# Down and output projections computed in two column halves, on PSUM bank sets that alternate from phase to phase

### What does this kernel compute?

```python
def layer_forward(x, mixer, ...):                       # D_MODEL 1024, D_FF 2816, one layer
    x = x + 0.5 * rms_norm(swiglu(rms_norm(x, g0), f1_g, f1_u, f1_d), g1)      # phase F1
    h = rms_norm(x, g2)                                                        # phase M
    q, k, v, u, gv, ga, gb = split(h @ w_in)
    u, vn = gelu(u), layer_norm(gelu(gv))
    attn, gm = mixer(q, k, v, u, vn)          # window attention; block-triangular spatial gate
    merged = sigmoid(ga) * (attn @ w_ba) + sigmoid(gb) * (gm @ w_bg)
    x = x + rms_norm(merged @ w_o, g3)
    x = x + 0.5 * rms_norm(swiglu(rms_norm(x, g4), f2_g, f2_u, f2_d), g5)      # phase F2
    return x
```

### Which lines change?

PSUM banks are now named through `bank(k, b)`, which flips the two sets of four from one phase to the next. The down and output projections run over columns 0 to 511 for all four row blocks first, in the four banks that the next phase will use first, and then over columns 512 to 1023 in the other four. The squares and the gain multiplications go by halves of a block, 128x512 each, the first half as soon as that half's products are complete; each of the four blocks has a buffer of its own (`post_buf`, in space that the phase has done with), so that all multiplications stand ahead of the Newton steps. The two partial sums of squares are added by one small operation. The waits at the start of a projection are now per row block (`hT`) and per chunk (`act`, `mg`) in place of one for everything. The pieces of `w_down` are laid out by column half to match. The rest of the diff renames banks.

```diff
+
+
+def down_parts(j):
+
+    if j < 5:
+        return [(0, [4 * j + i for i in range(4)])]
+    if j == 5:
+        return [(0, [20, 21]), (1, [0, 1])]
+    return [(1, [2 + 4 * (j - 6) + i for i in range(4)])]
...
-        stmp2 = stmp[:, 0:2, :].rearrange("p a b -> p (a b)")
+        postM = bufABC[:, 8:24, :].rearrange("p a b -> p (a b)").bitcast(F32)
+        postD, postE = scr, ustg
+        pss = sb("pss", [128, 2, 4], F32)
...
-        def bank(b):
+        def bank(k, b):
+
+            b = b ^ (4 * (k % 2))
             return ps[:, b * 512:(b + 1) * 512]
 
-        def bankbf(b):
-            return ps[:, b * 512:(b + 1) * 512].bitcast(BF16)
+        def bankbf(k, b):
+            return bank(k, b).bitcast(BF16)
+
+        def bank2(k, b):
+            b = b ^ (4 * (k % 2))
+            return ps[:, b * 512:(b + 2) * 512]
+
+        def post_buf(k, tt):
+
+            if SCHED[k][0] == "M":
+                return postM[:, tt * 1024:(tt + 1) * 1024]
+            return (postD if tt < 2 else postE)[:, (tt % 2) * 1024:(tt % 2 + 1) * 1024]
...
-                return [(dst.rearrange("p (fc n) -> p fc n", fc=2),
-                         W[kind][j * 256:(j + 1) * 256, :].rearrange("(fc p) n -> p fc n", p=128))]
+                res, at = [], 0
+                for half, fcs in down_parts(j):
+                    r0, n = fcs[0] * 128, len(fcs)
+                    res.append((dst[:, at:at + n * 512].rearrange("p (fc n) -> p fc n", fc=n),
+                                W[kind][r0:r0 + n * 128, half * 512:(half + 1) * 512].rearrange("(fc p) n -> p fc n", p=128)))
+                    at += n * 512
+                return res
...
-                        if serial(k - 1) and b // 2 < ptl.ntt:
-                            w.wait_ge("ym", k - 1, b // 2)
-                        elif ahead(k - 1) and pk == "M":
-                            if b < 6:
-                                w.wait_ge("sgb", k - 1, b + 2)
-                            else:
-                                w.wait_ge("ucopy", k - 1, b)
-                    o = bankbf(b).rearrange("p (c t) -> p c t", c=8)
+                        if serial(k - 1):
+                            if tt < ptl.ntt:
+                                w.wait_ge("ym", k - 1, 0, tt)
+                        elif pk != "M":
+                            begin(k - 1, b)
+                        elif b < 6:
+                            w.wait_ge("sgb", k - 1, b + 2)
+                        else:
+                            w.wait_ge("ucopy", k - 1, b)
+                    o = bankbf(k - 1, b).rearrange("p (c t) -> p c t", c=8)
...
-                if k and b // 2 < SCHED[k - 1][1].ntt:
-                    w.wait_ge("ym", k - 1, b // 2)
+                if k and b % 4 < SCHED[k - 1][1].ntt:
+                    w.wait_ge("ym", k - 1, b // 4, b % 4)
...
-                        w.wait_ge("silu", k, 21)
-                        w.wait_ge("act", k, 21)
-                        if ahead(k):
-                            hT_ready(k + 1)
-                    for tt in range(tl.ntt):
-                        for half in range(2):
-                            for lc in range(2):
-                                ins = e.matmul(out=bank(tt * 2 + half)[:P, :], lhsT=act[:, 2 * j + lc, tt * 128:tt * 128 + P],
-                                               rhs=ring[:, sd, lc * 1024 + half * 512:lc * 1024 + (half + 1) * 512],
-                                               start=(j == 0 and lc == 0), stop=(j == 10 and lc == 1))
-                        if j == 10:
-                            ins.then_inc(S["down"], up("down", k, tt))
+                    at = 0
+                    for half, fcs in down_parts(j):
+                        for tt in range(tl.ntt):
+                            if half == 0 and j == 0:
+                                if ahead(k) and tt < SCHED[k + 1][1].ntt:
+                                    w.wait_ge("hT", k + 1, tt)
+                                else:
+                                    begin(k, 4 + tt)
+                            elif fcs[0] == 0:
+                                w.wait_ge("act" if tt % 2 else "silu", k, 20 + tt // 2)
+                            for i, fc in enumerate(fcs):
+                                w.wait_ge("act", k, fc)
+                                ins = e.matmul(out=bank(k, 4 - 4 * half + tt)[:P, :], lhsT=act[:, fc, tt * 128:tt * 128 + P],
+                                               rhs=ring[:, sd, at + i * 512:at + (i + 1) * 512],
+                                               start=(fc == 0), stop=(fc == 21))
+                            if fcs[-1] == 21:
+                                ins.then_inc(S["down"], up("down", k, half, tt))
+                        at += len(fcs) * 512
                     if j < 10:
                         ins.then_inc(S["dpiece"], up("dpiece", k, j))
...
                 if ahead(k):
                     prenorm(k + 1)
-                    hT_ready(k + 1)
-                else:
-                    w.wait_ge("sgb", k, 7)
-                    w.wait_ge("ucopy", k, 7)
-                w.wait_ge("mg", k, 7)
                 for j in range(4):
                     n, slot = slot_of(k, 29 + j)
                     half, j2 = j // 2, j % 2
                     w.wait_ge("ring%d" % slot, n)
                     for tt in range(tl.ntt):
+                        if j == 0:
+                            if ahead(k) and tt < SCHED[k + 1][1].ntt:
+                                w.wait_ge("hT", k + 1, tt)
+                            elif tt < 2:
+                                w.wait_ge("sgb", k, 6 + tt)
+                            else:
+                                w.wait_ge("ucopy", k, 4 + tt)
+                        elif j == 2:
+                            w.wait_ge("t2" if tt % 2 else "t1", k, 6 + tt // 2)
                         for kcl in range(4):
                             kc = j2 * 4 + kcl
-                            ins = e.matmul(out=bank(tt * 2 + half)[:P, :], lhsT=mT[:, kc, tt * 128:tt * 128 + P],
+                            w.wait_ge("mg", k, kc)
+                            ins = e.matmul(out=bank(k, 4 - 4 * half + tt)[:P, :], lhsT=mT[:, kc, tt * 128:tt * 128 + P],
                                            rhs=ring[:, slot, kcl * 512:(kcl + 1) * 512], start=(kc == 0), stop=(kc == 7))
-                        if j == 3:
-                            ins.then_inc(S["down"], up("down", k, tt))
-                    if j < 3:
+                        if j2:
+                            ins.then_inc(S["down"], up("down", k, half, tt))
+                    if not j2:
                         ins.then_inc(S["dpiece"], up("dpiece", k, j))
...
-            def post_sq(k, newest):
+            def post_sq(k):
+
                 tl = SCHED[k][1]
+                newest = ("post", k - 1) if k else ("pre", 0)
                 w.wait_ge("nw", newest, 0)
-                for tt in range(tl.ntt):
-                    w.wait_ge("down", k, tt)
-                    if tt:
-                        w.wait_ge("sqo", k, tt - 1)
-                    e.activation(out=junk[:tl.P, :], in_=ps[:tl.P, tt * 1024:(tt + 1) * 1024], func=AF.Square,
-                                 accum_out=ssq[:tl.P, tt:tt + 1]).then_inc(S["sqo"], up("sqo", k, tt))
+                for half in range(2):
+                    for tt in range(tl.ntt):
+                        w.wait_ge("down", k, half, tt)
+                        if tt or half:
+                            w.wait_ge("sqo", k, half - (tt == 0), tt - 1 if tt else tl.ntt - 1)
+                        e.activation(out=junk[:tl.P, 0:512], in_=bank(k, 4 - 4 * half + tt)[:tl.P, :], func=AF.Square,
+                                     accum_out=pss[:tl.P, half, tt:tt + 1]).then_inc(S["sqo"], up("sqo", k, half, tt))
...
-                T = [tmpA, stmp2]
-
-                def ymul(tt):
-                    w.wait_ge("sqo", k, tt)
-                    if tt >= 2:
-                        w.wait_ge("xd", k, tt - 2)
-                    e.tensor_tensor(out=T[tt % 2][:P, :], in0=ps[:P, tt * 1024:(tt + 1) * 1024], in1=gb[:P, gi, :],
-                                    op=ALU.mult).then_inc(S["ym"], up("ym", k, tt))
-
                 pool_done(k - 1)
-                for tt in range(min(2, n)):
-                    ymul(tt)
-                w.wait_ge("sqo", k, n - 1)
+                for half in range(2):
+                    cols = slice(half * 512, (half + 1) * 512)
+                    for tt in range(n):
+                        w.wait_ge("sqo", k, half, tt)
+                        e.tensor_tensor(out=post_buf(k, tt)[:P, cols], in0=bank(k, 4 - 4 * half + tt)[:P, :],
+                                        in1=gb[:P, gi, cols], op=ALU.mult).then_inc(S["ym"], up("ym", k, half, tt))
+                e.tensor_tensor(out=ssq[:P, 0:n], in0=pss[:P, 0, 0:n], in1=pss[:P, 1, 0:n], op=ALU.add).then_inc(
+                    S["nw"], up("nw", ("sum", k), 0))
```

(56 more changed lines are left out.)

51 lines of the change are left out of this document (25 added, 26 removed).

### What did one profiled run look like?

The page is one execution under the profiler, slowest core; times in us unless marked ns, Lnnn a source line. Parts: engine busy times, 40 slices in busy tenths (PEclk is TensorE's granted clock), DMA queues, the critical chain, the costliest instruction groups (busy, mean ns, idle before and its releaser), DMA issues.

```text
span 3896.7 us, 49721 instructions; the slowest of 8 cores (3868.8 to 3896.7 us)
## 1 busy us (share of the span) xinstructions
PE 3335.5 (86%) x17326; PEld 1539.7 (40%) x17326; DVE 1102.4 (28%) x2580; ACT 1015.2 (26%) x1638; POOL 521.3 (13%) x415
## 2 busy tenths in 40 slices
PE   0139976879999998999989998999899998999976
PEld 0124433334444443444444444444344444444433
DVE  0212223432323223322332223322332233232221
ACT  0012112422242125122432224212512243222320
POOL 1111000100021002200210012000220021002200
PEclk9759976789989999999999999999899999999888
DMA  9999999975524443444434442444244443444223
GB/s 152 144 206 192 196 209 197 149 206 194 179 76 130 141 144 121 130 146 140 142 110 139 146 173 87 130 141 151 106 129 145 141 141 115 140 141 158 88 92 103
DMA packets 244098, 562.18 MB, mean 144 GB/s; under 512 B 38944, under 2 KB 115088, under 8 KB 243856
## 3 DMA queue, kind: packets, MB, share of 16 engines
q1 hardware_dynamic: 140192, 472.97, 38.7%
q0 software_dynamic: 103664, 86.03, 15.6%
HBM read 593.61 MB, written 69.13 MB: 170 GB/s over the span
## 4 chain that ended last, share of the span: by engine, by line
PE 74%; issue 6%; DVE 6%; DMA 5%; ACT 4%; another core or an unknown queue 3%; POOL 1%; DVEq 0%; ACTq 0%; SPq 0%; POOLq 0%
PE ps L415 43%; PE ps L456 15%; PE ps L577 3%; PE ps L652 3%; PE ps L479 2%; PE ps L478 2%; DMA wsc<-f1u 2%; DMA ring<-wsc 2%; PE ps L480 2%; ACT tmpB L710 1%; ACT tmpB L693 1%; DMA wsc<-f1d 1%; PE ps L496 1%; PE ps L401 1%
## 5 line engine op out<-in xcount | busy, mean ns | idle before, releaser
L415 PE MATMUL ps<-hT,ring 128*128 128x512 bf16 (+1 forms) x8712 | 1808.6, 370 | 176.6 <-DVE bufABC L950 63.5
L415 PEld LDWEIGHTS ps<-hT,ring 128*128 128x128 bf16 x8712 | 810.6, 102 | 1128.9 <-issue 281.4
L456 PE MATMUL ps<-ring,bufABC 128*128 128x512 bf16 (+1 forms) x2904 | 643.2, 383 | 47.6 <-DMA ring<-wsc 24.2
L725 ACT ACTIVATE sgt<-ps 128x512 f32<-128x512 f32 (+1 forms) x396 | 219.0, 554 | 1112.8 <-PE ps L415 985.3
L950 DVE TENSOR_TENSOR bufABC<-ps,sgt 128x512 bf16<-128x512 f32 (+1 forms) x396 | 250.4, 639 | 836.2 <-PE ps L415 785.9
L456 PEld LDWEIGHTS ps<-ring,bufABC 128*128 128x128 bf16 (+1 forms) x2904 | 285.1, 99 | 404.7 <-issue 73.5
L710 ACT ACTIVATE tmpB<-ps 128x1024 bf16<-128x1024 f32 (+1 forms) x99 | 101.4, 1024 | 1065.7 <-PE ps L456 667.0
L879 DVE TENSOR_TENSOR tmpA<-ps,gb 128x1024 f32<-128x1024 f32 (+1 forms) x51 | 62.3, 1221 | 785.3 <-ACT tmpB L710 785.3
L1111 POOL TENSOR_SCALAR tmpA<-tmpA,rstd 128x1024 f32<-128x1024 f32 x20 | 22.4, 1119 | 1738.4 <-DVE tmpA L879 1738.4
L762 ACT ACTIVATE PT<-ps 128x512 bf16<-128x512 f32 (+2 forms) x268 | 149.4, 573 | 141.7 <-PE ps L480 141.4
L652 PE MATMUL ps<-ring,bufD 128*128 128x512 bf16 (+1 forms) x528 | 130.7, 414 | 31.8 <-DVE hT L864 29.2
(11 more groups left out here) (161 smaller groups left out, 2153.3 us busy)
## 6 DMA issues: line engine op xcount, KB each, us to landing
ring<-wsc SPq DMA_DIRECT2D x891, 512.0 KB, 4.0
xbuf<-xp POOLq DMA_DIRECT2D x8, 2048.0 KB, 8.9
yp<-xbuf POOLq DMA_DIRECT2D x32, 512.0 KB, 6.6
wsc<-win POOLq DMA_DIRECT2D x17, 512.0 KB, 72.1
wsc<-f1g POOLq DMA_DIRECT2D x11, 512.0 KB, 55.3
wsc<-f1u POOLq DMA_DIRECT2D x11, 512.0 KB, 62.6
wsc<-f1d POOLq DMA_DIRECT2D x11, 512.0 KB, 66.6
wsc<-f2g POOLq DMA_DIRECT2D x11, 512.0 KB, 68.8
```

Of the source, the lines that this page charges most:

```text
L415: ins = e.matmul(out=bank(b)[:, 0:NC], lhsT=ring[:, slot, kc * 256 + lc * 128:kc * 256 + (lc + 1) * 128], rhs=rhs[:, kc, 0:NC], start=(kc ...
L456: ins = e.matmul(out=bank(tt * 2 + half)[:P, :], lhsT=act[:, 2 * j + lc, tt * 128:tt * 128 + P], rhs=ring[:, sd, lc * 1024 + half * 512:lc ...
L725: e.activation(out=sgt[:, fc % 2, 0:NC], in_=bank((fc % 2) * 2)[:, 0:NC], func=AF.Silu).then_inc(S["silu"], up("silu", k, fc))
```

### How fast was the old version?

| what | value |
|---|---|
| time, median of 3 (lowest to highest) | 4083.54 us (3880.41 to 4431.45) |
| the profiled execution's own time | 3898.32 us |
| its span, slowest core (all cores 3868.8 to 3896.7) | 3896.7 us |
| TensorE (PE) matmuls busy | 3335.5 us, 86% of the span |
| VectorE (DVE) / ScalarE (ACT) / GpSimd (POOL) busy | 28% / 26% / 13% |
| TensorE's mean granted clock, slowest core | 0.928 of full speed |
| share of the chain that ended last: PE / issue / DVE / DMA / ACT | 74% / 6% / 6% / 5% / 4% |

### What happened to the run time?

New time over old: 0.9701, so faster.

| | before | after |
|---|---|---|
| ratio of the times | | 0.9701, 95% interval 0.9673 to 0.9729 |
| the profiled execution's own time, us | 3898.32 | 3767.31 |
| span of its slowest core, us | 3896.7 | 3765.5 |
| TensorE matmuls busy, us | 3335.5 (86%) | 3273.8 (87%) |
| TensorE's mean granted clock, slowest core | 0.928 | 0.939 |

The kernel is faster by 3.0%. Some executions of either kernel fall into a slower state, and the median of 4083.54 us that stands ahead of the prediction is one of these; outside it the kernel before takes 3877 to 3898 us and the changed one 3764 to 3767, the ratios here compare only such executions, and 3.0% of 3882 us, a middle value for the kernel before, is 116 us.

The account below looks back on a forecast made before the run. TensorE, busy 86% of the span, was taken to bound the kernel; only its waits could be given back. Terms 36 + 18 + 16 + 8 + 30 = 108 us off 3898 gave about 3790 us, 8 times in 10 between 3745 and 3850.

Parts of the forecast that it names:

- The waits at the FFN starts: Start of FFN phases, first multiplications into `act`: about 2.8 us off each wait of 3.4, so 36 of 43.4 us.
- the serial end: Last, serial pre-norm and final post-norm at the kernel's end: about 4 us gained from each.
- the slower matmuls: Matmuls right after waits of 3 to 4 us: 1.7 us lost per wait, about 30 us regained.
- the other waits: Before `w_o`, for `hT`: 18 of 24.4 us gained; before the down projections, for the last `act`: 16 of 18.7.
- the start of the kernel: First 780 us, overlapping the conversion of the weights: no gain counted.
- The feared slowing of the conversion: Down pieces read in half-length rows: conversion might hold up first phases by 190 us, giving about 3980 us; slower, chance 0.05.

### Why was the prediction right in its mechanism and wrong in its largest term?

The main cause of the gain: TensorE idles less at the ends of the phases, and behind the shorter waits it mostly keeps its full clock (1.00 behind 1.38 us, where it was 0.60 behind 3.15). It comes from two parts of the change. The first is the early half: squares and multiplications of the first 512 columns are done while the second 512 are computed. With those squares held back to the end of the projection, and nothing else undone, the ratio went from 0.970 to 0.993. The second is the finer waits at the start of a down or output projection, per row block and per chunk: with one wait for all of `hT`, `act` and `mg` put back, it went to 0.984. The two losses together are more than the gain of 3.0%, because a post-norm of eight half squares that all start at the end is longer than the old one: TensorE's wait is then 4.5 to 4.8 us, against 3.15 to 3.42 before the change.

**The base and the sum.** The prediction took 108 us from the 3898 us of the profiled execution and wrote 3790 us; measured was 3767, within its range. From that base the forecast is a fall of 2.8%, and like against like the fall is 3.0%, about 116 us. The prediction did not give the share: beside the 4083.54 us that stood as the median before, 3790 reads as a fall of 7.2%. That 108 comes so near 116 is in part luck. The waits at the FFN starts, the serial end and the slower matmuls were put some 24 us too high; the other waits and the start of the kernel, some 25 to 29 too low.

**FFN starts, the step that failed: 36 us forecast, 20.6 measured.** The step was that two gain multiplications of 1.22 us move from behind the Newton steps to before the phase's end, and that the last square is half as long, so that the wait of 3.4 us falls by 2.8. At most starts it fell by 1.77 us, from 3.42 to 1.65 or from 3.15 to 1.38, and in all from 43.4 to 22.8. What the prediction left out is a collision: it took VectorE's two updates of `x`, which follow the Newton steps, at their old 2.48 us. With a buffer for every block, GpSimd updates its blocks at the same moment, and VectorE's pair takes 3.26 us, and in one phase 5.28. With GpSimd made to wait for VectorE, the pair took 2.48 us again, the wait of 1.65 us fell to 0.87, and the waits in all to 11.4: 32.0 us less than before the change, of the 36 forecast. The prediction also counted the full length of what was moved, where the Newton steps then wait for it: with the last two half multiplications (1.28 us) put back behind the Newton steps, these began 0.6 us sooner, the updates took 2.48 us, and an FFN phase took 117.66 us against 117.84.

**Slower matmuls behind a wait: 30 us forecast, some 26 measured.** In the 4 us behind an idle time of 3.15 us the granted clock was 0.60 of full speed before the change, and 1.00 behind 1.38 us after it. The same 192 matmuls behind the wait took 43.29 us before and 41.60 after, 1.7 us less, and the output projection ran from its first matmul to the next phase's in 1976.49 - 1962.20 = 14.29 us against 2038.65 - 2022.90 = 15.75. Ten of the 12 FFN starts after 900 us and six output projections make 10 x 1.7 + 6 x 1.5 = 26 us; the other two FFN starts still lose clock. With the squares held back, the clock behind 4.49 us of idling was 0.50, the lower of the two levels. The Trainium skill, page "TensorE: Matmul & The Clock Gate", section "Part 1: The HAM clock gate", describes a clock with a slow level as its default that activity raises to the fast one; the rows agree, with 0.50 and 1.00.

**The waits for `hT` and the last `act`: 18 and 16 us forecast, about 20 and 18.7 measured.** The wait ahead of the output projections fell from 24.4 us to 4.1, of which 0.7 are for `hT`, and the one for `act` ahead of the down projections from 18.7 to nothing. With both put back they were 23.8 and 19.3 us again, and the time rose by 0.0143 of the time before, 55 us. Some 39 of them are these two waits, slower matmuls behind the waits of 4 us are at most 6 x 1.5 = 9 more, and the rest was not followed.

**One FFN phase adds up.** It fell from 123.43 to 117.84 us, by 5.6: 1.77 of the wait at its start, 1.37 of the wait ahead of its down projection, 1.69 of slower matmuls. A short wait of 0.47 us among the gate and up products is gone too; the rest was not followed.

**The first 780 us: no gain forecast, 20 to 24 measured.** The prediction put this at nothing because the conversion of the weights runs there. On core 6 the mixer phase of the first prompt tile, the first phase to end after 780 us, ended at 836.0 us before and at 811.7 after; the median of the eight cores fell from 827.0 to 807.3. The early phases gain like the later ones: the second phase took 123.7 us before and 117.5 after on core 6, and between 300 and 540 us TensorE had no wait on a weight transfer at all before the change. The feared slowing of the conversion did not come: the median time to landing of the first FFN's down pieces was 66.6 us before and 61.9 after, and TensorE's waits on weight transfers in the first 1030 us were 92 us before and 96 after, on that core.

**The serial end: 8 us forecast, about 3 measured.** The wait of the last pre-norm fell only from 24.6 to 22.3 us, and from the last phase's last square to the end of the span it was 27.6 us before and 26.9 after on core 6. Squaring and scaling of `x` stand there, which the change does not touch.

**The alternating bank sets brought nothing that shows.** The prediction gave them no term. With the sets fixed the FFN phase took the same 117.84 us, and the ratio was 0.9719 (0.9701 to 0.9736), against 0.9701 with alternation. TensorE had waited for the post-norm's bank reads for 3.0 us in all after 900 us even before the change.

### What carries over to other kernels?

Where a reduction over the whole row closes a phase, cut the projection in column halves and let the vector engines finish the first half beneath the second: the gain is in the work that no longer stands ahead of the next phase's first result, not in the PSUM banks. Wait for the block that is needed next, not for all of them: that was worth 1.4% here. Count a wait of TensorE with what comes behind it, since at the FFN starts an idle time of 3 us mostly cost another 1.7 and one of 1.4 cost nothing more. And look at what a faster post-norm sets in motion: two engines that are released by the same event may hold each other up, and a cost that was right while one of them came later is then too low.

### What did the hardware show that was not expected?

VectorE and GpSimd slow each other when both update tensors in SBUF at the same moment. VectorE's two updates (two tensors in, one out, 128x1024 f32) took 3.26 us together and GpSimd's scaling of a 128x1024 block 2.19 us when they started together; one behind the other they took 2.48 and 1.12. Taken singly, VectorE's two updates in the first case are:

```profile
1982.66 1.28 DVE L937 SCALAR_TENSOR_TENSOR xbuf<-bufABC,rstd,xbuf 128x1024 f32<-128x1024 f32 x1 [0.17 <-DVE rstd L886]
...
1983.86 2.06 DVE L937 SCALAR_TENSOR_TENSOR xbuf<-bufABC,rstd,xbuf 128x1024 f32<-128x1024 f32 x1
```

The Trainium skill, page "SBUF — State Buffer", section "SBUF: two separate sides", says that the two engines share a pair of ports as an exclusive lock, and that a VectorE operation with two SBUF inputs takes part in it. The rows agree: here VectorE's first update kept its own time, GpSimd's scaling took 1.1 us longer, and VectorE's second update then took 0.8 longer. Where GpSimd started 0.18 us ahead, its scaling kept its 1.12 us and VectorE's pair took 5.28.

The clock of TensorE did not fall behind every long wait: behind 3.59 us at one FFN start it was 0.50 on core 4, and behind 3.58 us at the same place 1.00 on core 6. What decides it no run here shows.
